# Four result buffers and late shift sums in the first stage of a decoder layer

### What does this kernel compute?

```python
mod = (c @ w_mod[l] + b_mod[l])[:, None, :]
shift, scale, gate = jnp.split(mod.astype(jnp.float32), 3, axis=-1)
h = (_standardize(x) * (1.0 + scale) + shift).astype(dt)        # x: 2048 x 1024
proj = h @ w_in[l]
(q_a, k_a, v_a, z_a, q_b, f_b, i_b, z_b,
 pre_c, post_c, u_c, z_c, g_a, g_b, g_c) = jnp.split(proj, splits, axis=-1)
...
# stick-breaking attention on q_a, k_a, v_a; gated recurrence on q_b, f_b, i_b; short convolution
merged = (jax.nn.sigmoid(g_a) * (y_a @ w_branch[l, 0]) + jax.nn.sigmoid(g_b) * (y_b @ w_branch[l, 1])
          + jax.nn.sigmoid(g_c) * (y_c.astype(dt) @ w_branch[l, 2]))
y = (merged @ w_out[l]).astype(jnp.float32)
r = alpha * x.astype(jnp.float32) + (1.0 + gate) * y
x = (_standardize(r) * ln_g[l] + ln_b[l]).astype(dt)
```

### What does the change do?

All key blocks are now made without the shift. The shift columns are summed later, on VectorE alone, and are added to all 2048 columns before the values need them, one block of 512 ahead. Results of keys go to four buffers: the two `ev` and the two raw weight buffers. The second key block (products 4 to 7) has places of its own, in columns of the high and low parts that are filled later. The high and low halves of a key product leave by one DMA, except in the second block. The four pieces of key weights are loaded into four buffers at once. The odd tiles of later pairs are normalised by GpSimd, the scale column's bias is added by ScalarE, and the value tiles go in their natural order.

```diff
-V_TILES = [range(12, 16), range(0, 4), range(4, 8), range(8, 12)]
+V_TILES = [range(t, t + 4) for t in range(0, NT, 4)]
...
-SECOND = {5: (0, 1), 6: (2, 3), 7: (4, 5)}
+SECOND = {6: (0, 1), 7: (2, 3)}
...
-NORMALISE_AT = {4: 3, 7: 4, 8: 5, 13: 6, 14: 7}
-SUM_SHIFT_AT = {9: (0, 1), 11: (2, 3), 12: (4, 5), 13: (6, 7)}
-SHIFT_COL_AT = first_key(3) + 3
-ADD_SHIFT_AT = first_key(4)
+NORMALISE_AT = {1: 3, 6: 4, 7: 5, 12: 6, 13: 7}
+SUM_SHIFT_AT = {13: (0,), 14: (1, 2), 15: (3, 4), 16: (5, 6), 17: (7,)}
+SHIFT_COL_AT = max(SUM_SHIFT_AT)
+AGAIN = [(at, width, k) for at, width in ((0, 512), (512, 512), (1024, 512), (1536, 256), (PRE_T, OWN)) for k in range(KD)]
+AGAIN_AT = [N_KEYS - WB + r // 2 if r < KD else N_KEYS + r - KD if r < 3 * KD else N_KEYS + 2 * KD + (r - 3 * KD) // 2
+            for r in range(len(AGAIN))]
+AGAIN_DONE = [max(r for r in range(len(AGAIN)) if AGAIN[r][0] // P // 4 == g) + 1 for g in range(NT // 4)]
...
-DMAS = [{"k": 2, "v": 1, "f": int(c == NC - 1), "i": int(c >= NTP)}[kind] for kind, _, _, c in PRODUCTS]
+DMAS = [{"k": 2 if c == 1 else 1, "v": 1, "f": int(c == NC - 1), "i": int(c >= NTP)}[kind] for kind, _, _, c in PRODUCTS]
+KEY_PLACES = [(0, None), (1, None), (2, None), (3, None), None, None, None, None, (0, 0), (0, 1), (1, 0), (1, 1),
+              (2, None), (3, None), (0, None), (1, None)] + 2 * [(0, 0), (0, 1), (1, 0), (1, 1)]
+RAW_STORES = [12, 13]
...
+        raw_keys = [w["raw"][0][:], w["raw"][1][:]] + flat_ev
+        bufs = [ev[0][:], ev[1][:]] + [w["raw"][i][:].rearrange("p (a b) -> p a b", a=2) for i in range(2)]
...
             def load_keys_piece(j):
-                if j >= 2:
-                    sp.wait_ge(k_lo_done, 2 * (j - 1))
...
             def load_piece(j):
                 if j < 2:
-                    sp.wait_ge(k_lo_done, 2 * (K_PIECES - 1 + j))
+                    sp.wait_ge(stored[place(RAW_STORES[j])], stored_by(RAW_STORES[j]))
...
             def load_shift(k):
-                sp.wait_ge(turned, BANK0[2 if k % 4 < 2 else 3])
+                sp.wait_ge(turned, BANK0[4])
                 after(sp, shift_summed, k - 3)
-                sp.dma_start(xt[:, 4 + k % 4, :], w_mod[k]).then_inc(shift_loaded[k % 4], 16)
+                sp.dma_start(xt[:, k % 4, :], w_mod[k]).then_inc(shift_loaded[k % 4], 16)
...
             def modulate(c, k):
...
-                if c < SHIFTED:
-                    ins = nc.scalar.activation(h(0, at, width, k), bank, ACT.Copy, scale=mod[:, 1, k:k + 1])
-                else:
-                    act.wait_ge(shift_ready, 1)
-                    ins = nc.scalar.activation(h(0, at, width, k), bank, ACT.Identity, scale=mod[:, 1, k:k + 1], bias=mod[:, 0, k:k + 1])
-                ins.then_inc(h_hi_done, 1)
+                nc.scalar.activation(h(0, at, width, k), bank, ACT.Copy, scale=mod[:, 1, k:k + 1]).then_inc(h_hi_done, 1)
...
             def store(n):
...
+                    if key_spot(n) is None:
+                        first = width * (half_of(n) or 0)
+                        nc.scalar.dma_start(scr["k"][:, b * P:(b + 1) * P, at:at + width].rearrange("a p t -> p a t"),
+                                            bufs[buffer_of(n)][:, :, first:first + width]).then_inc(s, 16)
+                        return
...
@@ vector
+            def sum_shift(i):
+                row = xt[:, i % 4, :]
+                dve.wait_ge(shift_loaded[i % 4], 16 * (i // 4 + 1))
+                nc.vector.scalar_tensor_tensor(row, row, 1.0, c_row, ALU.mult, ALU.mult, accum_out=shift_sums[:, i:i + 1]
+                                               ).then_inc(shift_summed, 1)
...
@@ gpsimd
-            def times_c(i):
-                row = xt[:, 4 + i % 4, :]
-                pool.wait_ge(shift_loaded[i % 4], 16 * (i // 4 + 1))
-                nc.gpsimd.tensor_tensor(row, row, c_row, ALU.mult).then_inc(shift_times_c, 1)
-
-            def add_shift(c, k):
-                i = KD * (c - SHIFTED) + k
-                at, width = KEYS[c]
-                pool.wait_ge(low_made, MADE[c, k])
-                nc.gpsimd.tensor_scalar(h(1, at, width, k), low[i % 2], 1.0, mod[:, 0, k:k + 1], ALU.mult, ALU.add).then_inc(shift_added, 1)
+            def normalise(pair):
+                t = 2 * pair + 1
+                pool.wait_ge(shift_done, pair + 1)
+                nc.gpsimd.tensor_scalar(xt[:, t % SLOTS_X, :], xt[:, t % SLOTS_X, :], mv[:, t, 0:1], rstd[:, t:t + 1],
+                                        ALU.subtract, ALU.mult).then_inc(xhat_odd, 1)
...
@@ attention
-                plus, minus = (0.0, 0.0) if j == NKC - 1 else (z_bias[:, sign, b, hd:hd + 1] for sign in range(2))
+                plus, minus = (z_bias[:, sign, b, hd:hd + 1] for sign in range(2))
```

More of the change, by code:

```diff
@@ L153, with key_spot, buffer_of, half_of @@
 I_PRE = [n for n in range(NPROD) if PRODUCTS[n][0] == "i" and PRODUCTS[n][3] < NTP]
-DMAS = [{"k": 2, "v": 1, "f": int(c == NC - 1), "i": int(c >= NTP)}[kind] for kind, _, _, c in PRODUCTS]
-def paired(n):
-    return PRODUCTS[n][0] == "v" or PRODUCTS[n][0] == "k" and KEYS[PRODUCTS[n][3]][1] <= 256
+DMAS = [{"k": 2 if c == 1 else 1, "v": 1, "f": int(c == NC - 1), "i": int(c >= NTP)}[kind] for kind, _, _, c in PRODUCTS]
+KEY_PLACES = [(0, None), (1, None), (2, None), (3, None), None, None, None, None, (0, 0), (0, 1), (1, 0), (1, 1),
+              (2, None), (3, None), (0, None), (1, None)] + 2 * [(0, 0), (0, 1), (1, 0), (1, 1)]
+RAW_STORES = [12, 13]
+def key_spot(n):
+    return n - first_key(1) if n < N_KEYS and KEY_PLACES[n] is None else None
+def buffer_of(n):
+    return KEY_PLACES[n][0] if n < N_KEYS else n % 2
+def half_of(n):
+    if n < N_KEYS:
+        return KEY_PLACES[n][1]
+    return n // 2 % 2 if PRODUCTS[n][0] == "v" else None
 def place(n):
-    return n % 2 + 2 * (n // 2 % 2) if paired(n) else n % 2
+    return 8 + key_spot(n) if key_spot(n) is not None else 2 * buffer_of(n) + (half_of(n) or 0)
 def stored_by(n):
@@ L172, in quarters @@
 def quarters(n):
-    half = place(n) // 2
+    if key_spot(n) is not None:
+        return set()
+    buf, half = buffer_of(n), half_of(n)
     if PRODUCTS[n][0] == "v":
[L176 to L179, removed]
+        return {(buf, half, 0), (buf, half, 1)}
+    if half is not None:
+        return {(buf, 0, half), (buf, 1, half)}
+    return {(buf, 0, 0)} if PRODUCTS[n][0] == "i" else {(buf, p, h) for p in range(2) for h in range(2)}
 def before_in_buffer(n):
     last = {}
-    for m in range(n % 2, n, 2):
+    for m in range(n):
         last.update({q: m for q in quarters(m)})
@@ L207, in prefix @@
         ev = [sb(f"ev{i}", [P, 2, 512]) for i in range(2)]
+        flat_ev = [e[:].rearrange("p a b -> p (a b)") for e in ev]
+        raw_keys = [w["raw"][0][:], w["raw"][1][:]] + flat_ev
+        bufs = [ev[0][:], ev[1][:]] + [w["raw"][i][:].rearrange("p (a b) -> p a b", a=2) for i in range(2)]
         left = sb("left", [P, 2, 513])
@@ L234, in prefix @@
         scale_loaded, scale_summed, scale_ready = [s_(f"scale_loaded{i}") for i in range(KD)], s_("scale_summed"), s_("scale_ready")
-        shift_loaded, shift_times_c = [s_(f"shift_loaded{i}") for i in range(4)], s_("shift_times_c")
+        shift_loaded = [s_(f"shift_loaded{i}") for i in range(4)]
         shift_summed, shift_ready = s_("shift_summed"), s_("shift_ready")
@@ L239, in prefix @@
         x_loaded, w_loaded = [s_(f"x_loaded{i}") for i in range(SLOTS_X)], [s_(f"w_loaded{i}") for i in range(2)]
+        keys_loaded = [s_(f"keys_loaded{i}") for i in range(K_PIECES)]
         k_hi_done, k_lo_done = s_("k_hi_done"), s_("k_lo_done")
@@ L249, in prefix @@
         acc_done, taken, low_taken = s_("acc_done"), s_("taken"), s_("low_taken")
-        stored = [s_(f"stored{i}") for i in range(4)]
+        stored = [s_(f"stored{i}") for i in range(12)]
         f_done, k_done, carried, scanned, kd_done = s_("f_done"), s_("k_done"), s_("carried"), s_("scanned"), s_("kd_done")
@@ L275, in bank_of, with key_part @@
             return m, turn_bank(m)[:, at:at + KEYS[c][1]]
-        def key_cols(n):
+        def key_part(n, part):
             width = KEYS[PRODUCTS[n][3]][1]
-            at = width * (place(n) // 2)
-            return slice(at, at + width)
+            if key_spot(n) is not None:
+                return (hp_hi, hp_lo)[part][:, key_spot(n), KEYS[4][0]:KEYS[4][0] + width]
+            at = width * (half_of(n) or 0)
+            return bufs[buffer_of(n)][:, part, at:at + width].bitcast(F32R)
         def h(part, at, width, k):
@@ L333, in load_shift @@
             def load_shift(k):
-                sp.wait_ge(turned, BANK0[2 if k % 4 < 2 else 3])
+                sp.wait_ge(turned, BANK0[4])
                 after(sp, shift_summed, k - 3)
-                sp.dma_start(xt[:, 4 + k % 4, :], w_mod[k]).then_inc(shift_loaded[k % 4], 16)
-            for t in range(4):
-                load_x(t)
+                sp.dma_start(xt[:, k % 4, :], w_mod[k]).then_inc(shift_loaded[k % 4], 16)
+            load_x(0)
+            load_x(1)
```

(136 more changed lines are left out.)

99 lines of the change are left out of this document (40 added, 59 removed).

### What does the profiler show before the change?

One profiled execution on the slowest core, in us unless ns is written; L12 is line 12 of the kernel. 1 busy time (PEld: TensorE's weight loads), 2 busy tenths in 40 slices (PEclk: granted clock), 3 DMA queues, 4 the chain that ended last, 5 costly groups with the idle time before them and its releaser, 6 DMA issues. The chain is left out here.

```text
span 853.3 us, 13976 instructions; the slowest of 8 cores (830.1 to 853.3 us)
## 1 busy us (share of the span) xinstructions
PE 766.5 (90%) x5604; PEld 724.3 (85%) x5604; DVE 470.4 (55%) x665; ACT 347.1 (41%) x576; POOL 322.4 (38%) x288
## 2 busy tenths in 40 slices
PE   4883596988999999999999899899899999999975
PEld 2663585988999988998899899899899999999975
DVE  5742744545743433003320069957687887888566
ACT  4321544333322212121121133234487878877432
POOL 2202241444531212011220257643567677696111
PEclk9895797999999999999999999998999999999998
DMA  8955468464533301001020165584377686682571
GB/s 269 292 71 110 118 178 163 85 188 146 173 128 133 87 1 62 1 2 63 0 63 1 49 229 168 144 209 143 113 183 192 161 213 152 174 237 84 152 220 49
DMA packets 54369, 111.03 MB, mean 130 GB/s; under 512 B 5025, under 2 KB 28577, under 8 KB 53282
## 3 DMA queue, kind: packets, MB, share of 16 engines
q1 hardware_dynamic: 38896, 90.19, 38.0%
q10 hardware_dynamic: 15410, 19.96, 9.6%
HBM read 89.16 MB, written 18.87 MB: 127 GB/s over the span
## 5 line engine op out<-in xcount | busy, mean ns | idle before, releaser
L85 PE MATMUL a_acc<-w_hi,a_hp_hi 128*128 128x256 f32 x448 | 129.7, 289 | 5.3 <-DVE a_ev L761 2.9
L85 PE MATMUL a_acc<-w_lo,a_hp_hi 128*128 128x256 f32 x448 | 127.1, 284 | 0.0
L85 PE MATMUL a_acc<-w_hi,a_hp_lo 128*128 128x256 f32 x448 | 126.8, 283 | 0.0
L85 PE MATMUL a_acc<-a_hp_hi,w_hi 128*128 128x512 f32 (+1 forms) x288 | 106.2, 369 | 10.1 <-POOL a_hp_lo L886 8.4
L77 POOL TENSOR_TENSOR w_lo<-w_raw,w_hi 128x1024 fp32r<-128x1024 f32 x28 | 69.9, 2495 | 116.9 <-ACT w_hi L71 116.9
L85 PE MATMUL a_acc<-a_hp_lo,w_hi 128*128 128x512 f32 (+1 forms) x288 | 102.3, 355 | 0.0
L85 PE MATMUL a_acc<-a_hp_hi,w_lo 128*128 128x512 f32 (+1 forms) x288 | 102.2, 355 | 0.0
L2011 POOL TENSOR_TENSOR c_hit<-c_hit,c_left 128x512 f32<-128x512 f32 (+1 forms) x64 | 75.3, 1178 | 45.9 <-DVE c_left L1882 44.4
L85 PEld LDWEIGHTS a_acc<-w_hi,a_hp_hi 128*128 128x128 f32 x448 | 85.1, 190 | 6.0 <-DVE a_ev L761 3.3
L85 PEld LDWEIGHTS a_acc<-w_hi,a_hp_lo 128*128 128x128 f32 x448 | 85.3, 190 | 0.0
L85 PEld LDWEIGHTS a_acc<-w_lo,a_hp_hi 128*128 128x128 f32 x448 | 84.9, 190 | 0.0
(11 more groups left out here) (262 smaller groups left out, 2044.2 us busy)
## 6 DMA issues: line engine op xcount, KB each, us to landing
w_raw<-in_w_all SPq DMA_DIRECT2D x66, 512.0 KB, 5.9
a_arena<-in_x SPq DMA_DIRECT2D x16, 512.0 KB, 8.4
a_arena<-in_w_mod SPq DMA_DIRECT2D x16, 512.0 KB, 6.3
values<-a_ev ACTq DMA_DIRECT2D x32, 256.0 KB, 2.5
b_raw<-in_w_all SPq DMA_DIRECT2D x16, 512.0 KB, 4.9
a_rows<-in_w_mod SPq DMA_DIRECT2D x8, 512.0 KB, 11.2
keys<-a_ev ACTq DMA_DIRECT2D x16, 256.0 KB, 5.8
keys<-a_ev ACTq DMA_DIRECT2D x32, 128.0 KB, 3.5
```

The lines of the kernel that those rows point to most:

```text
L85: mm = nc.tensor.matmul(out, a, b, start=start and n == 0, stop=stop and n == 2)
```

### How long did it take before?

| | us |
|---|---|
| median of 3 runs | 845.71 (845.52 to 854.04) |
| the profiled execution, its own time | 855.28 |
| its span (slowest core, core 6) | 853.3 |
| spans of the 8 cores | 830.1 to 853.3 |
| TensorE matmul busy | 766.5 (90%) |
| VectorE, ScalarE, GpSimd busy | 470.4, 347.1, 322.4 |
| DMA: read, written | 89.16 MB, 18.87 MB |

### What happened to the run time?

Change in run time: +2.0%.

The changed kernel takes 869.19 us median (861.38 to 876.22), the kernel before 849.88 us beside it (845.52 to 854.98). The ratio is 1.0195, 95% interval 1.0103 to 1.0288: it is slower, by about 2%, 17 to 19 us. Executions that took over 1.5% longer than the fastest of their kernel, or in which one die ran over 1% longer at a lower clock, are left out of every ratio here. The profiled execution took 869.12 us, and its slowest core, core 1, 867.4 us.

A forecast was written before the change was run, and what follows sets the result against it. TensorE was taken to bound the kernel, at 90% of the span. Idle time 26 us plus clock 9 less new wait 6 gave 29 us off 845.7, so 817 us, between 804 and 836 in 8 cases of 10.

The forecast's parts named there:

- 29 us faster: Whole kernel: 26 us idle time and 9 us clock saved, less 6 us new wait, off 845.7 us.
- TensorE bounds the kernel: Whole kernel: TensorE at 90% of the span, and 49.99 us busy in a stretch of 50 from 200 us on.
- time of the first stage is neither lost nor won again later: First stage: what it loses is never given back, and what it saves moves the end.
- four buffers take the waits for key stores and for the normalisation away: Key products: ScalarE's 26.4 us for key stores and TensorE's 25.0 us for the late normalisation were to go.
- 10 of the 35.7 us of idle time between 50 and 175 us stay: TensorE, 50 to 175 us: 26 us of idle time go; 10 stay, as DMA share is already 0.60.
- 9 of the clock's 13: TensorE, 50 to 175 us: mean clock 0.85 against 1.00 later costs 13 us, of which 9 were to go.
- the sums cost about 6 us of new wait: Before the first value product: eight sums inside four products of the last key block add about 6 us.
- the row it was worked out from: Profile row of the kernel before: one sum and one product stand 2.57 us apart, 168.36 to 170.94 us.
- the way to a slower kernel: Key stores: DMA engines, not buffers, set the pace; idle time stays, near 853 us; slower by over 1% given 0.05.

### Why was the prediction wrong?

Forecast was 817 us, 29 us faster; measured was 869 us, 17 to 19 us slower. The main cause is where the sums with the shift stand among the value products. Products 0 to 23 are keys and 24 to 55 are values, in four blocks of eight. With the shift left out of all keys, every block of values needs sums before it can start, and its last sum stands in the program behind the last product of the block before. It then passes VectorE, ScalarE and GpSimd while TensorE stands still, at products 32, 40 and 48, for 3.9 to 6.2 us each, and TensorE goes on at about half its clock for some us. From the first result of the values to the last the changed kernel took 111.0 us (median of the eight cores of the profiled execution), the kernel before 87.1.

Two runs show it. With the same sums placed two for each product, and nothing else altered, the values took 93.1 us, and the kernel took 0.9901 of the time before instead of 1.0195, some 25 us less. On cores at full clock, those whose mean granted clock is at least 0.95, that was 831.7 us instead of 850.6. The kernel before, with nothing altered but its value tiles in natural order, so that its sums too end right ahead of their block, lost 17 us on such cores, 859.0 against 841.9 us.

On cores at full clock the 18.9 us that this order costs outweigh what the buffers gained, and they end 8.8 us slower with the change (850.6 against 841.9 us). The rest of the 17 to 19 us is that in 4 of 5 executions of the changed kernel a pair of cores ran at a lower clock and set the end. Why they did is open.

The steps of the prediction:

- That TensorE bounds the kernel, and that time of the first stage is neither lost nor won again later: right in the main. By the medians of eight cores the changed kernel was 12.7 us behind after its last value and 16.2 us behind at the end. Single cores moved by some us: core 6 from 5.9 us behind to 0.1, core 4 from 21.4 to 25.6.
- That four buffers take the waits for key stores and for the normalisation away: right in kind. ScalarE's 26.4 us in six waits on core 6 of the kernel before became 12.5 us in one on core 1, and at product 12, in the middle of the keys, the changed kernel was 25.6 us ahead on core 6 and 13.6 us on core 4. The forecast was read from core 6, which waited longest but one for its stores; core 4 had 13.7 us of these waits.
- That 10 of the 35.7 us of idle time between 50 and 175 us stay, so that 26 go, with 9 of the clock's 13: wrong. TensorE is still idle for 30.8 us there and its mean clock is 0.84 (core 1), and before it was 0.85. The new idle time is of another kind: 8.5 us for the extra column that takes the shift itself through the product of the own keys, and which now needs the shift before anything else does, and 15.2 us ahead of the first value product. The same stretch of clock time also holds a later part of the work, so the lead is the better measure: at the first value it was 18.4 us on core 6 and 11.4 us by the medians of eight cores, where the sum had 29.
- That the sums cost about 6 us of new wait, for the eight inside the last key block: this is the step that failed. For these eight the size was off: 15.2 us measured. By the row it was worked out from, sums 2.57 us apart, eight sums take 20.6 us and four products 10.3, which makes 10 and not 6; measured from the first to the last they took 23.0 us, as ScalarE, VectorE and GpSimd also split the weights of the values between them and ScalarE waited 3.2 us for these weights to arrive. Above all the step stopped at the first block. The diff asks for all sums of a block at the head of each of the three later blocks, and that was put at nothing. On core 6 TensorE's idle time inside the values rose from 3.8 to 14.0 us and its busy time for the same products from 83.7 to 97.7, at a clock of 0.92 instead of 1.00: 24.3 us in all.
- That the way to a slower kernel is that the DMA engines set the pace (853 us; its own terms, 845.7 and 6, make 852): not what happened. With two transfers instead of one for each key product the wait for the late store was 12.3 us instead of 12.5. With the sums two for each product and the 4 MB of shift rows not loaded, on another chip, cores at full clock took 830.6 us instead of 831.7, and the wait ahead of the first value stayed at 15.5 us. In the stretch from 50 to 175 us the DMA engines moved 154 GB/s at a busy share of 0.57, against 121 at 0.60 before.

The Trainium skill says in "TensorE: Matmul & The Clock Gate", section "HAM oscillation — how this bites in real kernels", that repeated idle gaps of TensorE throttle its clock to half, so that a gap costs more than its own length. The trace agrees: after a wait of about 4 us TensorE did 19 matmuls in 4.04 busy us at a granted clock of 0.51, and 52 in 6 us at 1.00.

What the change was good for is real but smaller than forecast. With the sums two for each product and all of them two products earlier, the wait ahead of the first value fell from 15.9 to 5.0 us, and cores at full clock took 826.4 us, 15.5 us less than before, against the 29 forecast. The kernel as a whole gained little of it (849.7 us, ratio 0.9971), since more cores ran at a lower clock.

### What carries over to other kernels?

When work is moved behind another stage "one block ahead", look at the last item of the block, not at the mean rate: if it is issued with the last product before the block that needs it, its whole latency over all engines is a wait at every block boundary, and TensorE's lower clock after the wait makes it dearer still. Finish a block's inputs some products before its head: here the same sums caused no wait at the three later blocks when they were due four to eight products earlier. And when an order in the old kernel looks arbitrary, as the tiles 12 to 15 ahead of tile 0 did, ask what slack it gives before it is made natural.

### What did the hardware show that was not expected?

**A clock of 0.81 on pairs of cores.** In the profiled execution of the changed kernel cores 0 and 1 ran the values at 0.81 of 2.4 GHz while core 2 of the same die had 1.00. The same stretch, 264 to 276 us, core 0 first and core 2 then:

```profile
264.00:276.00 12.00, 12.00 (x92) 12.00 (x92) 3.81 (x6) 3.67 (x6) 0.96 (x1) 0.81 0.22 82
```

```profile
264.00:276.00 12.00, 12.00 (x103) 12.00 (x103) 5.03 (x9) 4.58 (x6) 2.81 (x1) 1.00 0.51 150
```

TensorE is busy throughout on both and does 92 matmuls against 103. Such cores took 864.0 us in the changed kernel where the others took 850.6 (medians). In the three executions that have them and enter the ratio, the slowest such core took 864.6 to 867.6 us and the slowest of the others 855.7 to 859.2, so they add 5 to 12 us to the end.

How often it came, of all executions whose clocks are on record: 4 of 5 of the changed kernel, 3 of 4 with two transfers for each key product, 6 of 10 with two sums for each product, all 10 with the sums two products earlier still, 3 of 4 of the kernel before with natural tiles, and 2 of 19 of the kernel before itself. What brings it on is not settled. It isn't the waits inside the values alone, as it is most frequent in a kernel without them, and it isn't the denser first stage alone, as the kernel before has it too, and often with natural tiles. It was only counted; no experiment was made on it.

The Trainium skill tells in "TensorE: Matmul & The Clock Gate", section "Seeing it yourself", of a peak-current limiter that takes a whole die to 13/16 of the clock. The size agrees, 0.81; the extent does not, as here two cores of a die had it and the other two did not. A whole die at once was seen as well: in one execution of the kernel before cores 4 to 7 had a mean clock of 0.81 and took 894.5 to 909.5 us, while cores 0 to 3 had 0.96 to 0.97.

**GpSimd is slow at the normalisation.** Subtracting a mean and multiplying by a reciprocal, 128x1024 in f32, took VectorE 0.81 us and takes GpSimd 3.78 us. On core 1 TensorE waited for it twice, 4.5 us in all.
